# A gated delta rule in a two-layer block: the inverses of the chunk matrices built from compact diagonal blocks on small TensorE tiles

## The edit

The full matrices of the levels go. `t32` and `n32` hold the inverse of the 32x32 diagonal blocks and its transpose for all heads in 32 columns a head, `n64` the transpose of the 64x64 block in the upper half, `tt` the finished matrix. The level products run on 32x32 and 64x64 tiles of the array (`pe_products_16` to `pe_joined_64`), each level's products and joins spread between the `gate_part` and `branch` pieces; their results are copied by VectorE, ScalarE and GpSimd, which also sets `tt` to zero. The transposes and masks go. VectorE's order changes: the roundings `low_next` stand in other places, one before the first substitution, one before the second. The output projection's first k tiles move forward into the first block.

```diff
-        tus = (tu0, at("tu1", B + 109568, [P, 4, 4, P]), at("tu2", B + 68096, [P, 4, 4, P]))
-        dms, ats, als, xss = (dm0, dm, dm), (at0, at_, at_), (al0, al, al), (xs0, xs, xs)
+        TT = (None, B + 109568, B + 68096)
+        tt = (None, *(at(f"tt{s}", TT[s], [P, 8, P]) for s in (1, 2)))
+        n64 = (None, *(at(f"n64_{s}", TT[s] + 4096, [P, 8, 64]) for s in (1, 2)))
+        t32 = (None, *(at(f"t32_{s}", TT[s] + 6144, [P, 8, 32]) for s in (1, 2)))
+        n32 = (None, *(at(f"n32_{s}", TT[s] + 7168, [P, 8, 32]) for s in (1, 2)))
+        dms, ats, als = (dm0, dm, dm), (at0, at_, at_), (al0, al, al)
...
+            def inverse(s, clear_after):
+                pool.wait_ge(S("c16"), s)
+                nc.gpsimd.tensor_copy(xs16[:, :, BLOCK:32], bc(cst("eye32", lo=BLOCK), 8)).then_inc(S("xs16_eye"), 1)
+                clear_after()
+                own.link(nc.gpsimd.memset(tt[s][:], 0.0))
+                nc.gpsimd.memset(n64[s][0:32, :, 32:64], 0.0).then_inc(S("cleared"), 1)
+                pool.wait_ge(S("cleared"), s)
+                after(pool, f"n{s}_4")
+                for k in range(2):
+                    r = slice(32 * k, 32 * k + 32)
+                    nc.gpsimd.tensor_copy(n64[s][r, :, r], n32[s][r]).then_inc(S("n64_blocks"), 1)
+                    pool.wait_ge(S("n64_blocks"), 2 * s - 1 + k)
+                after(pool, f"t{s}_4")
+                for k in (2, 3):
+                    r = slice(32 * k, 32 * k + 32)
+                    nc.gpsimd.tensor_copy(tt[s][r, :, r], t32[s][r]).then_inc(S("tt_blocks"), 1)
+                    pool.wait_ge(S("tt_blocks"), 2 * s - 3 + k)
+
+            def spread_read():
+                for k in range(3):
+                    full(pool, f"spread1_{k}")
+
+            inverse(1, spread_read)
+            inverse(2, lambda: pool.wait_ge(S("ke"), 2))
...
+            def blocks_joined(s):
+
+                b = full(act, f"n{s}_4")
+                is_free(nc.scalar.copy(n32[s][:, :, 0:BLOCK], wide(b[:, 0:P], BLOCK)), f"n{s}_4")
+
+            def products_32(s):
+                b = full(act, f"x{s}_5_0")
+                is_free(nc.scalar.activation(xs32[32:64], wide(b[32:64, 0:256], 32), ACT.Copy, scale=-1.0), f"x{s}_5_0")
+
+            def upper_blocks(s):
+                after(act, f"t{s}_4")
+                act.wait_ge(S("cleared"), s)
+                for k in range(2):
+                    r = slice(32 * k, 32 * k + 32)
+                    nc.scalar.copy(tt[s][r, :, r], t32[s][r]).then_inc(S("tt_upper"), 1)
+
+            def joined_32(s):
+                b = full(act, f"y{s}_5_0")
+                nc.scalar.copy(n64[s][32:64, :, 0:32], wide(b[32:64, 0:256], 32))
+                is_free(nc.scalar.copy(tt[s][0:32, :, 32:64], wide(b[0:32, 0:256], 32)), f"y{s}_5_0")
+
+            def even(a):
+                return a.rearrange("p (n e) w -> p e n w", e=2)[:, 0]
+
+            def products_64(s):
+                b = full(act, f"x{s}_6")
+                nc.scalar.activation(even(xs64[64:P]), wide(b[64:P, 0:256], 64), ACT.Copy, scale=-1.0)\
+                    .then_inc(S("xs64_even"), 1)
+
+            def joined_64(s):
+                b = full(act, f"y{s}_6")
+                nc.scalar.copy(even(tt[s][0:64, :, 64:P]), wide(b[0:64, 0:256], 64)).then_inc(S("tt_even"), 1)
...
             def first_level(s):
 
-                same = cst("ones16").rearrange("p (b i) -> p b i", i=BLOCK)
+
+                same = cst("same32").rearrange("p (b i) -> p b i", i=BLOCK).unsqueeze(1).to_broadcast([P, 8, 2, BLOCK])
+                own.link(nc.vector.tensor_tensor(t32[s][:].rearrange("p h (b i) -> p h b i", i=BLOCK), same,
+                                                 y16[:, 0:8].unsqueeze(2).to_broadcast([P, 8, 2, BLOCK]), ALU.mult))
+                nc.vector.transpose(n32[s][:].rearrange("p h i -> p (h i)"), t32[s][:].rearrange("p h i -> p (h i)"))\
+                    .then_inc(S("first_level"), 1)
                 if s == 1:
-                    nc.vector.tensor_tensor(tus[0][:, 0, 2].rearrange("p (b i) -> p b i", i=BLOCK), same,
-                                            bc(y16[:, 8], P // BLOCK), ALU.mult)
-                for a in range(4):
-                    ins = nc.vector.tensor_tensor(tus[s][:, a, 2:4].rearrange("p h (b i) -> p h b i", i=BLOCK),
-                                                  same.unsqueeze(1).to_broadcast([P, 2, P // BLOCK, BLOCK]),
-                                                  y16[:, 2 * a:2 * a + 2].unsqueeze(2).to_broadcast([P, 2, P // BLOCK, BLOCK]),
-                                                  ALU.mult)
-                ins.then_inc(S("first_level"), 1)
+                    nc.vector.tensor_tensor(tu0[:, 0, 2].rearrange("p (b i) -> p b i", i=BLOCK),
+                                            cst("ones16").rearrange("p (b i) -> p b i", i=BLOCK),
+                                            bc(y16[:, 8], P // BLOCK), ALU.mult).then_inc(S("first_meta"), 1)
+
+            def products_16(s):
+                b = full(dve, f"x{s}_4")
...
+            def joined_16(s):
+                b = full(dve, f"t{s}_4")
+                is_free(nc.vector.tensor_copy(t32[s][:, :, BLOCK:32], wide(b[:, 0:P], BLOCK)), f"t{s}_4")
+
+            def products_32(s):
+                b = full(dve, f"x{s}_5_1")
+                is_free(nc.vector.tensor_scalar(xs32[96:P], wide(b[96:P, 0:256], 32), -1.0, None, ALU.mult), f"x{s}_5_1")
+
+            def joined_32(s):
+                b = full(dve, f"y{s}_5_1")
+                dve.wait_ge(S("cleared"), s)
+                is_free(nc.vector.tensor_copy(tt[s][64:96, :, 96:P], wide(b[64:96, 0:256], 32)), f"y{s}_5_1")
+
+            def odd(a):
+                return a.rearrange("p (n e) w -> p e n w", e=2)[:, 1]
+
+            def products_64(s):
+                b = full(dve, f"x{s}_6")
+                is_free(nc.vector.tensor_scalar(odd(xs64[64:P]), wide(b[0:64, 0:256], 64), -1.0, None, ALU.mult), f"x{s}_6")
+
+            def joined_64(s):
+                b = full(dve, f"y{s}_6")
...
             blocks(1)
             low_next()
+            low_next()
             substitution(1)
             first_level(1)
-            mask(1, 0, 4)
-            mask(1, 1, 4)
+            products_16(1)
+            joined_16(1)
+            products_32(1)
+            joined_32(1)
+            products_64(1)
+            joined_64(1)
+            decayed_queries(1)
+            for g, name in enumerate(("s0_0", "s0_1")):
+                b = full(dve, name)
+                is_free(nc.vector.tensor_copy(st[:, 4 * g:4 * g + 4], wide(b[:], P)), name)
+            decay_arg(2, 0)
+            residual(1, 0)
+            residual(1, 1)
+            decay_arg(2, 1)
             low_next()
-            low_next()
-            mask_next(1, 4)
-            right(1, 4, 0)
-            right(1, 4, 1)
-            for g in range(2):
-                b = full(dve, f"s0_{g}")
-                is_free(nc.vector.tensor_copy(st[:, 4 * g:4 * g + 4], wide(b[:], P)), f"s0_{g}")
-            mask_next(1, 5)
-            right(1, 5, 0)
-            right(1, 5, 1)
-            decayed_queries(1)
-            residual(1, 0)
-            decay_arg(2, 0)
-            decay_arg(2, 1)
-            residual(1, 1)
-            right(1, 6, 0)
-            right(1, 6, 1)
-            dve.wait_ge(S("al_ready"), 2 * (NLEVEL - FIRST_LEVEL))
             triangles(2, 0)
             triangles(2, 1)
...
             new_state(1)
+            low_next()
             decayed_queries(2)
             dve.wait_ge(S("ke"), 2)
             substitution(2)
             first_level(2)
-            mask(2, 0, 4)
-            mask(2, 1, 4)
+            branch(0)
+            products_16(2)
             residual(2, 0)
+            joined_16(2)
+            products_32(2)
             residual(2, 1)
-            for n in range(FIRST_LEVEL, NLEVEL):
-                if n < NLEVEL - 1:
-                    mask_next(2, n)
-                else:
-                    branch(0)
-                    low_next()
-                right(2, n, 0)
-                right(2, n, 1)
+            joined_32(2)
+            products_64(2)
+            joined_64(2)
...
             gate_part(10, 0, 8)
-            gate_part(11, 0, 4)
-            pe_first_level(pe, 1)
-            gate_part(11, 4, 8)
+            gate_part(11, 0, 1)
+            pe_products_16(pe, 1)
+            gate_part(11, 1, 3)
+            pe_joined_16(pe, 1)
+            gate_part(11, 3, 4)
+            pe_products_32(pe, 1)
+            gate_part(11, 4, 5)
+            pe_joined_32(pe, 1)
+            gate_part(11, 5, 8)
             pe_gdn(pe)
...
-        def pe_first_level(pe, s):
+        DIAGONAL = [slice(32 * g, 32 * g + 32) for g in range(4)]
+
+        def pe_products_16(pe, s):
 
             pe.wait_ge(S("first_level"), s)
-            for g in range(2):
-                b = fill(f"first_x{s}_{g}")
-                for q in range(4):
```

(258 more changed lines are left out.)

18 lines of the change are left out of this document (removed), and 7 rows, old and new, of the table off.

## The program it belongs to

```python
decay = jnp.exp(jnp.where(tri_incl, gc[..., :, None] - gc[..., None, :], -jnp.inf))
kb = k * beta[..., None]
A = jnp.where(tri_strict, jnp.einsum('bhncd,bhnsd->bhncs', kb, k) * decay, 0.0)
eye = jnp.eye(C, dtype=jnp.float32)
Tm = lax.linalg.triangular_solve(A + eye, jnp.broadcast_to(eye, A.shape),
                                 left_side=True, lower=True, unit_diagonal=True)
u = jnp.einsum('bhncs,bhnse->bhnce', Tm, v * beta[..., None])
w = jnp.einsum('bhncs,bhnsd->bhncd', Tm, kb * jnp.exp(gc)[..., None])
...
def step(S, inp):
    qe, at, u_i, w_i, kt, gl = inp
    v_new = u_i - jnp.einsum('bhcd,bhde->bhce', w_i, S)
    o = jnp.einsum('bhcd,bhde->bhce', qe, S) + jnp.einsum('bhcs,bhse->bhce', at, v_new)
    S = S * gl[..., None, None] + jnp.einsum('bhcd,bhce->bhde', kt, v_new)
    return S, o
```

## Baseline

| | |
|---|---|
| median of 3 runs | 1255.58 us (1255.45 to 1258.73) |
| the profiled execution | 1255.62 us, span 1253.8 us |
| TensorE (PE) busy | 1240.3 us, 99% |
| VectorE (DVE) busy | 918.2 us, 73% |
| ScalarE (ACT) busy | 699.1 us, 56% |
| GpSimd (POOL) busy | 174.6 us, 14% |
| chain that ended last | PE 88%, DVE 7%, ACT 3% |

### Its profile

How to read it: one execution, slowest core, us unless ns; L and a number is a source line. 1 busy time by engine, 2 the same in 40 slices (tenths; PEclk the granted TensorE clock), 3 DMA queues, 4 the chain that set the end, 5 groups by cost and what they waited for, 6 DMA issues and landing times.

```text
span 1253.8 us, 23324 instructions
## 1 busy us (share of the span) xinstructions
PE 1240.3 (99%) x9041; PEld 1164.2 (93%) x9041; DVE 918.2 (73%) x1290; ACT 699.1 (56%) x1082; POOL 174.6 (14%) x113
## 2 busy tenths in 40 slices
PE   9999999999999999999999999999999999999998
PEld 8998999999989998889998989999889998999986
DVE  6887864978778774457744548999758777999954
ACT  5556455654456443444345557666547567766652
POOL 0000151000000000000000001664300000466410
PEclk9999999999999999999999999999999999999999
DMA  7553433411456555555553455555565444455562
GB/s 300 182 182 110 154 114 113 156 36 68 172 185 213 174 198 177 192 196 173 194 193 121 148 176 171 191 180 188 206 217 181 154 157 162 169 190 178 193 231 95
DMA packets 30315, 212.84 MB, mean 170 GB/s; under 512 B 3488, under 2 KB 3616, under 8 KB 5152
## 3 DMA queue, kind: packets, MB, share of 16 engines
q1 hardware_dynamic: 29088, 206.53, 47.5%
q0 software_dynamic: 1152, 5.24, 1.3%
HBM read 210.71 MB, written 1.05 MB: 169 GB/s over the span
## 4 chain that ended last, share of the span: by engine, by line
PE 88%; DVE 7%; ACT 3%; issue 1%; DMA 0%; DVEq 0%; POOL 0%; SPq 0%; ACTq 0%; POOLq 0%
PE lin L540 51%; PE lin L702 22%; DVE wlo L513 3%; PE lin L567 2%; PE lin L2887 2%; ACT whi L506 1%; PE lin L569 1%; PE aux L2629 1%; PE aux L2601 1%; PE aux L725 1%; PE aux L2487 1%; ACT lm L1377 1%; PE aux L2557 1%; ACT lm2a L1377 0%; PE aux L2433 0%
## 5 line engine op out<-in xcount | busy, mean ns | idle before, releaser
L513 DVE TENSOR_TENSOR wlo<-raw,whi 128x2048 fp32r<-128x2048 f32 x183 | 422.4, 2311 | 167.0 <-ACT whi L506 166.5
L506 ACT CAST whi<-raw 128x2048 fp32r<-128x2048 f32 x192 | 365.3, 1906 | 175.3 <-DMA raw<-in_stream 143.2
L540 PE MATMUL lin<-xhi,whi 128*128 128x256 f32 (+2 forms) x1616 | 460.2, 285 | 1.0 <-DVE wlo L513 1.0
L540 PE MATMUL lin<-xlo,whi 128*128 128x256 f32 (+2 forms) x1616 | 455.8, 282 | 0.0
L540 PE MATMUL lin<-xhi,wlo 128*128 128x256 f32 (+2 forms) x1616 | 455.7, 282 | 0.0
L540 PEld LDWEIGHTS lin<-xhi,whi 128*128 128x128 f32 x1616 | 305.6, 189 | 2.9 <-DVE wlo L513 1.3
L540 PEld LDWEIGHTS lin<-xhi,wlo 128*128 128x128 f32 x1616 | 305.8, 189 | 0.0
L540 PEld LDWEIGHTS lin<-xlo,whi 128*128 128x128 f32 x1616 | 304.3, 188 | 0.4
L865 POOL TENSOR_TENSOR fu<-fs,ft 128x256 f32<-128x256 f32 x44 | 107.3, 2439 | 259.2 <-ACT fs L1479 259.2
L2294 DVE SCALAR_TENSOR_TENSOR ft<-fy,par,ft 128x254 f32<-128x254 f32 (+1 forms) x176 | 114.8, 691 | 5.9 <-DVE ft L2294 0.2
L540 PE MATMUL lin<-whi,xhi 128*128 128x256 f32 x256 | 73.9, 288 | 0.0
(11 more groups left out here) (454 smaller groups left out, 2137.3 us busy)
## 6 DMA issues: line engine op xcount, KB each, us to landing
raw<-in_stream SPq DMA_DIRECT2D x193, 1024.0 KB, 4.9
gp<-in_gains POOLq DMA_DIRECT2D x6, 512.0 KB, 3.9
c<-in_const SPq DMA_DIRECT2D x1, 1460.0 KB, 16.2
h<-in_x SPq DMA_DIRECT2D x2, 544.0 KB, 4.5
c<-in_const POOLq DMA_DIRECT2D x1, 1024.0 KB, 6.6
ht<-in_xtok POOLq DMA_DIRECT2D x1, 1024.0 KB, 9.9
out<-ht SPq DMA_DIRECT2D x1, 512.0 KB, 2.6
out<-ht SPq DMA_DIRECT2D x2, 256.0 KB, 2.0
```

What stands on the lines that cost most here:

```text
L506: nc.scalar.copy(whi[:, s0 % 4], raw[:, s0 % 4]).then_inc(hi_ready, 1)
L513: nc.vector.tensor_tensor(wlo[:, s0 % 4], raw[:, s0 % 4], whi[:, s0 % 4].bitcast(F32), ALU.subtract).then_inc(lo_ready, 1)
L540: ins = nc.tensor.matmul(out, a, b, start=start and n == 0, stop=stop and n == 2)
```

## Expected

TensorE was taken to bound the kernel: -28 (removed) + 24 (small passes) + 13 (waits) = +9 us, shaded to 1262 us because small passes may be shorter than 0.04 us; range 1250 to 1274.

## Measured

New time over old: 1.0109, so slower.

| | before | after |
|---|---|---|
| median | 1255.51 us | 1270.34 us (1267.9 to 1271.41, 4 runs) |
| ratio | | 1.0109, 95% interval 1.0087 to 1.0131 |
| profiled execution, span | 1253.8 us | 1268.7 us |

The account below looks back on a forecast made before the run.

Parts of the forecast that it names:

- -28 us for the work that goes: Delta rule, both token blocks: full-size products and transposes removed, 26.6 us, plus the 1.2 us wait for ScalarE's exponentials and a smaller one.
- +13 for the waits: Delta rule: 7.3 us new wait in the first block, 2.5 in the second, 3 for short waits and tile-shape changes.
- TensorE bounds the kernel, so work and waits count in full: Whole kernel: TensorE is busy 99% of the span, idling little more than 1.5 us around the delta rule.
- The rounding ahead of the substitution makes TensorE wait 7.3 us; 2.5 us in the second block: Before the diagonal blocks: VectorE rounds first, to about 245.6 us; blocks come about 254.4, TensorE asks at 247.1.
- 304 small passes a block at 0.04 us, 12.2 us: Delta rule's level products: 152 small-tile products a block, two passes each, adding 24 us for both blocks.
- the strongest way to the other side: Small passes on different tiles overlap, starting every 0.02 us: 12 us added instead of 24, about 1251 us; faster given 0.15.
- The row that the forecast leaned on: Profile row with 32-column weights: sixteen passes in 1.12 us, one every 0.05 us, 272 columns streamed; basis for 0.04 us.

## Looking back

### Why the prediction named the right waits and missed half of the loss

The forecast was 1262 us, slower by 6.5; the change made it slower by 14.8. The strongest single wait was right, the size was not, and the direction was partly luck: with the small passes priced as they measured, the forecast's own sum (-28 us for the work that goes, +9.6 for the small passes, +13 for the waits) would have said about 5 us faster. The kernel became slower through two costs that the forecast put at nothing, the start addresses (7.5 us) and the half clock (8.8 us).

**The main cause, in numbers.** Two faults of about equal weight lie on top of a small gain. (1) Start addresses: the shorter constants move every activation tensor from a multiple of 64 bytes to 32 bytes past one, and each of about 1,300 matmuls of 512 columns takes 0.2333 instead of 0.2289 us and each of some 5,900 of about 256 columns up to 0.0006 us more: 5.7 + up to 3.5 us. Padding the constants by 32 bytes alone gave 1270.34 -> 1262.79 us; the same padding in the kernel before gave 1255.81 -> 1263.35 us. (2) The roundings ahead of the substitutions: putting them back behind alone gave 1261.98 us, and moving them ahead in the kernel before, with nothing else, cost 10.1 us. With both mended the changed kernel takes 1253.14 us, 0.26% less than before, although the clock still halves in it.

**"TensorE bounds the kernel, so work and waits count in full."** Held: it is 99% busy before, and the waits show in the time.

**"The rounding ahead of the substitution makes TensorE wait 7.3 us; 2.5 us in the second block."** Held: the profile shows 7.3 us and 2.8 us. It could be computed because the order of each engine is in the program and ScalarE's cast of that slot had its time in the trace.

**"304 small passes a block at 0.04 us, 12.2 us."** Much too dear, by more than twofold. 64 passes of 32x32 with 16 columns took 0.73 us in all, of which the last alone lasts 0.18: (0.73 - 0.18) / 63 = 0.009 us from one start to the next. At full clock a block's seven groups take about 4.8 us (0.73 + 1.28 + 0.69 + 0.70 + 0.68 + 0.68, the 1.28 for two groups of 64), 0.016 us a pass and not 0.04. That is even below the 0.02 us that the forecast named as the strongest way to the other side, where the passes overlap. That rival put the time then at about 1251 us (its terms, -28 + 12 + 13, give 1252.5); its passes came true and its time did not. The row that the forecast leaned on streams 272 columns, so its 0.05 us is probably the time of the columns and not of the issue; no run varies the columns alone. The Trainium skill, TensorEngine Tiling (Array Packing), Instruction Overhead, gives about 60 cycles of overhead a matmul, which at 2.4 GHz would be 25 ns as an estimate; the 9 ns from start to start here are below it, and the measurement decides. Key Properties, on the same page of the Trainium skill, say that different tiles can load weights and multiply in parallel; the trace agrees, for a pass that lasts 0.18 us is followed by the next after 0.009.

**Missing: the clock.** The forecast priced the wait and not what follows it. Within the 7.3 us without work, at about 253 us, the granted clock fell to its lower level, 0.50, and it stayed there until about 260 us, and from 303.4 to 324.0 us again; with the waits filled by thrown-away work it was 1.00 throughout the delta rule and the time fell by 8.8 us. The Trainium skill, TensorE: Matmul & The Clock Gate, What's actually happening, says that the throttled state is the default and activity releases it. The trace agrees: the clock fell without work and came back behind about 5 us of it. What exactly sets it off is open. It fell behind a wait of 2.8 us ahead of the second block's small passes, and it held behind one of 1.5 us among full-size products. With the roundings later, where the waits ahead of the first small passes were 0.9 us at most but 3.0 of 8 us idle in all, it fell in both blocks all the same. In the kernel before it fell once too, with no small tile near: 0.50 from 116 to 119 us, behind 0.8 us without work.

**Missing: the addresses.** The forecast looked only at the stretch that the change rewrites. The list of constants was in the diff, and it shifts every tensor behind it. The Trainium skill, SBUF — State Buffer, Operand start alignment, asks for a start at a multiple of the element size and says of this rule that it "is about legality, not speed". Both layouts here are legal by it, and they differ by 7.5 us.

**The sum again.** Removed 28.1 (with the waits of 1.5); small passes 2 x 4.8 = 9.6; waits 7.3 + 2.8 + 1.6 + 0.8 + 0.8 with no releaser, and 1.0 more ahead of the next layer, 14.3; half clock 8.8: -28.1 + 9.6 + 14.3 + 8.8 = +4.6. With the addresses mended the measured loss is 7.0 us, so 2.4 us are left over; switches between tile shapes and between the small and the full products may be in it, which no run isolates. The addresses are the other 7.5 us.

So the forecast came near the delta rule's own loss of about 7 us for mixed reasons: 14 us too much for the passes (24 against 9.6), about 9 us missing for the clock, and other waits near what it allowed; what it had no term for was the other half.

### What to carry to other kernels

When a change resizes anything in front of other tensors in SBUF, compare start addresses first: measure the pitch of matmuls in an untouched layer of both traces, not their duration, and pad before judging the change. A rounding, copy or cast that depends on another engine does not belong ahead of the chain that TensorE asks for next; move it behind, and look in the trace for the time its input is ready. Price a wait of TensorE with the slow stretch that may come with it: here the half clock cost 8.8 us on top of 10.1 us of waits. And when executions of one kernel differ, lay their granted clocks beside their times before reading a gain of a few us.

### What the runs showed of the hardware

- The pitch of fp32r matmuls depends on the start address of the activations: for 512 columns 0.2333 us at 32 bytes past a multiple of 64, 0.2289 us in the layout of before, 0.2266 us in the padded changed layout. The last two are both multiples of 64; seen from the constants' start, which is a multiple of 64 itself, they lie at 64 bytes past a multiple of 128 and at a multiple of 128, which may be why, but no run separates it.
- Passes with 16 columns on 32x32 tiles start every 0.009 us, those with 32 columns every 0.016, those with 64 columns on 64x64 tiles every 0.03, against 0.11 for full-size ones of 128 columns. A group of 64 of them can stand idle for 0.6 to 1.8 us in the middle with no releaser (0.6 us in the changed kernel, 3.2 us in two waits with the roundings later). The cause was not isolated.
- The half clock varies from one execution of a kernel to the next: with both faults mended, ten executions had mean granted clocks of 0.987 to 0.995 and took 1256.6 to 1249.4 us.
